# A hybrid decoder layer on eight cores: the split copies of the transposed attention weights move ahead of the next unit's sigmoids and scans

## The chip, the cores and the metric

The kernel runs on all 8 cores of one Trainium2 chip, in one launch. Each core computes 256 of the 2048 tokens of the output, with no exchange between cores: a core projects the keys and values of all the tokens before its own again. The metric is the time of the slowest core in device microseconds (us), as the median of several runs. The profiled execution of each kernel is one further run.

## The reference, cut to what matters

One layer: a mixer (four groups of multi-scale causal pooling beside eight heads of stick-breaking attention, both from one input projection, joined by one output projection), then a gated MLP with a causal depthwise convolution, each with RMSNorm before and after. What matters here is the attention:

```python
z = jnp.einsum('bhqd,bhkd->bhqk', qi, kf) * scale
causal = key_pos[None, :] < q_pos[:, None]
log_1m_beta = jnp.where(causal, jax.nn.log_sigmoid(-z), 0.0)
stick = lax.cumsum(log_1m_beta, axis=3, reverse=True) - log_1m_beta
a = jnp.where(causal, jnp.exp(jax.nn.log_sigmoid(z) + stick), 0.0)
return jnp.einsum('bhqk,bhkd->bhqd', a, vf)
```

The weight of a key is sigmoid(z) times the product of 1 - sigmoid(z) over all keys between it and the query. All is in float32.

## The kernel before, in words

**Split numbers.** TensorE multiplies float32 values that are split into a high part, rounded to the matmul's narrower float type, and a low part, the rest. ScalarE makes the high part by a copy into that type; VectorE or GpSimd makes the low part by subtracting the copy from the source. Products take two or three passes over the parts.

**Units and groups.** A core goes backwards over the tokens in 8 groups of 256 keys, its own 256 tokens first (group 0). A unit is one step of attention: the two heads of a pair against 256 keys for 128 of the core's queries (a 128 x 512 tile). Per group there are 4 pairs times 2 query blocks, and, from group 1 on, one narrow unit for two extra "halo" tokens of all heads: 71 units. In group 0 the first query block sees only 128 keys.

**What one unit does.** `scores` (TensorE, L1538 and L1542; halo L1528) writes z into one of two PSUM tiles `z_ps`. `sigmoids` (ScalarE, L663 and L664) writes `beta` = sigmoid(z) to SBUF and overwrites z with sigmoid(-z). `scan` (VectorE, L995) runs two multiplying scans over the keys, one per head, into `stick`. `weigh` (GpSimd, L1310) multiplies `beta` and `stick` into `weight` and passes the carry to the next group. `turn` (TensorE, L1561; halo L1555) transposes `weight` into one of two PSUM tiles `wT_ps`. `high_weight` (ScalarE, L678; halo L672) copies `wT_ps` into the high half of `wT`, and `low_weight` (VectorE, L1008; halo L1003) writes `wT_ps` minus that copy into the low half; the subtraction reads one tile in PSUM and one in SBUF. `weigh_values` (TensorE, L1583; halo L1574), after the second query block of a pair, multiplies both halves with the values of the group, and `add_output` (VectorE, L1028) adds the result to `o_acc`.

**The order of the work.** Each engine runs its own instruction stream, written out as one loop over 74 steps (`for i, (s, j, work) in enumerate(steps)`), with semaphores between them. In step i

- TensorE does `scores(i)`, `turn(i - 2)`, `weigh_values` of unit i - 3 if that closes a pair, and then the step's `work`: a part of the projection of the next group's values ("V", 1 or 2 blocks of products per step), its keys ("K", one pair), or in the tail of the mixer the pool branch: "U" pool inputs (L1484), "G" pool products (L1492), "WP" output products (L1512). All of these go through the helper at L1415 to L1417.
- ScalarE first does the high parts of what the previous step's work made (values L632, keys L640 and L641, pool L715 and L716), then `sigmoids(i)`, then `high_weight(i - 2)`, then high parts of new x (L600; of the core's own x L604), squares, pool and output weights (L616, L692).
- VectorE first takes what the previous step's work made (keys L947, then their low parts L954; values L937; pool L1046 and L1050), then `scan(i)`, then `low_weight(i - 2)`, `add_output`, and then the means of the pool branch (L1037, L1039) and low parts of the core's own x (L906), of pool weights (L899) and of output weights (L1059).
- GpSimd does `weigh(i)`, then low parts of x (L1293), and in the tail the running sums of the pool branch (L1331).

The waits that tie the unit's steps together: `scores(u)` waits for `scan(u - 2)` (its `z_ps` is free then), `sigmoids(u)` for `scores(u)` and for the multiply of u - 2 (its `beta` is free then), `scan(u)` for both sigmoids, `weigh(u)` for the scan, `turn(u)` for the multiply and for `low_weight(u - 2)`, `high_weight(u)` for `turn(u)`, `low_weight(u)` for `high_weight(u)`, `weigh_values(v)` for the `low_weight` of its closing unit. A wait holds up everything behind it in its engine's stream. The sigmoids of a halo unit also wait for a sum that VectorE makes ahead of its scan (L980).

DMA goes out from SP alone, in a stream of its own, behind semaphores that say when a buffer is free.

Of the kernel before, what the change touches and what calls it, by code (L numbers as in the profile page):

```python
# [62 lines left out]
def build(nc, a, out):  # L63
# [28 lines left out]
    n_units = len(units)  # L92
# [8 lines left out]
    def value_of(u):  # L101

        return value_at[min(c for c in closing if c >= u)]
# [43 lines left out]
    def values_end(item):  # L147
        return item[0] == "V" and item[2] == len(value_parts[item[1]]) - 1
# [23 lines left out]
    with stack:  # L172
# [293 lines left out]
        with nc.Block() as block:  # L466
# [123 lines left out]
            def _(act):  # L590
# [75 lines left out]
                def high_weight(u):  # L666
                    g, p, t, w = units[u]
                    act.wait_ge(turned, u + 1)
                    if p is None:
                        if g >= 2:  # L670
                            act.wait_ge(values_done, halo_values[g - 2] + 1)
                        act.activation(haloT[:, :, :, 0, :], wT_ps[u % 2][:, 0:blocks * 2 * heads].rearrange("p (b h j) -> p b h j", b=blocks, j=HALO),  # L672
                                       ACT.Copy).then_inc(hi_done, 1)
                        return
                    i = pair_count[value_of(u)]
                    if i >= 2:
                        act.wait_ge(values_done, pair_values[i - 2] + 1)
                    act.activation(*wT_views(u, 0), ACT.Copy).then_inc(hi_done, 1)  # L678

                def wT_views(u, part):  # L680
                    g, p, t, w = units[u]
                    dst = wT[pair_count[value_of(u)] % 2].rearrange("p (e b) s q -> p e b s q", e=2)
                    nb = w // P
                    return (dst[:, :, 0:nb, part, t * P:(t + 1) * P],
                            wT_ps[u % 2].rearrange("p (e b q) -> p e b q", e=2, b=blocks)[:, :, 0:nb, :])
# [32 lines left out]
                def root_of(dst, src, width, wait, count, sem):  # L718
                    act.wait_ge(wait, count)
                    act.activation(dst[:, :], src, ACT.Sqrt, scale=1.0 / width, bias=eps[:, 0:1]).then_inc(sem, 1)  # L720
# [36 lines left out]
                for i, (s, j, work) in enumerate(steps):  # L757
                    for item in steps[i - 1][2] if i else []:
                        if values_end(item):
                            high_v(item[1])  # L760
                        elif item[0] == "K":
                            high_k(item[1], item[2])
                        elif item[0] == "G":
                            pooled_parts(item[1])
                        elif item[0] == "WP":
                            take_pooled(item[1])
                        elif item[0] == "SSP":
                            root_of(rp_b, bank_at[use_of[item]][:, 0:own], d_pool, pj_ready, use_of[item] + 1, pool_root)
                    if i < n_units:
                        sigmoids(i)  # L770
                    for b in queries_at(i):
                        high_queries(b)
                    if i == 0:
                        high_x(kc - 1)
                    if 0 <= i - 2 < n_units:
                        high_weight(i - 2)
                    for part in x_splits(s, j):
                        high_x(part)
                    for tile in squares_at(s, j):
                        squares(tile)  # L780
                    if roots_at(s, j):
                        root(*roots_at(s, j))
                    for b in wu_at(s, j):
                        high_u(b)
                    for b in wo_at(s, j):
                        high_o(b)
                    if s == n_sub and j in finish_at:
                        turn_half(finish_at[j])
                    if s == n_sub and j - 1 in finish_at:
                        high_heads(finish_at[j - 1])  # L790
# [98 lines left out]
            def _(dve):  # L889
# [163 lines left out]
                def invert(tile, wait, count, sem):  # L1053
                    dve.wait_ge(wait, count)
                    dve.reciprocal(tile[:, :], tile[:, :]).then_inc(sem, 1)
# [72 lines left out]
                for i, (s, j, work) in enumerate(steps):  # L1128
                    for item in steps[i - 1][2] if i else []:
                        if values_end(item):  # L1130
                            low_v(item[1])
                        elif item[0] == "R":
                            take_spread(item[1])
                        elif item[0] == "K":
                            take_k(item[1], item[2])
                            low_k(item[1], item[2])
                        elif item[0] == "U":
                            take_u(item[1])
                        elif item[0] == "G":
                            take_group(item[1])  # L1140
                        elif item[0] == "SSP":
                            invert(rp_b, pool_root, 1, rp_done)
                    if i < n_units:
                        scan(i)
                    for b in queries_at(i):
                        take_q(b)
                    for b in queries_at(i):
                        low_queries(b)
                        if b == n_q - 1:
                            halo_queries()  # L1150
                    if 0 <= i - 2 < n_units:
                        low_weight(i - 2)
                    if i - 3 in value_at:
                        add_output(value_at[i - 3])
                    if roots_at(s, j):
                        reciprocals(root_index[roots_at(s, j)[0]])
                    if 2 <= s < n_sub and j == 2:
                        spread(s)
                    if s == n_sub and MEANS_ON_POOL < j <= n_u:
                        mean(j - 1)  # L1160
                    if s == n_sub - 1:
                        for part in x_splits(s, j):
                            low_own(part)
                    for b in wu_at(s, j):
                        low_u(b)
                    for b in wo_at(s, j):
                        low_o(b)
                    if s == n_sub and j in finish_at:
                        join_half(finish_at[j])
                    if s == n_sub and j - 1 in finish_at:  # L1170
                        low_heads(finish_at[j - 1])
# [10 lines left out]
                for b in range(kc):  # L1182
# [8 lines left out]
                    elif b in FOLD_AFTER:  # L1191

                        i = FOLD_AFTER.index(b)
# [51 lines left out]
                for j in range(n_ff):  # L1245
# [16 lines left out]
                    if j % 3 == 0 and 0 < j <= 3 * 2 * blocks:  # L1262
                        i = j // 3 - 1
# [522 lines left out]
```

## Time and profile before

| | us |
|---|---|
| median of 3 runs | 627.87 (626.13 to 628.16) |
| the profiled execution | 626.56 |
| its span, slowest core (core 5) | 624.8 |
| spans of the 8 cores | 617.4 to 624.8 |

| engine | busy us | share of the span |
|---|---|---|
| TensorE, matmul (PE) | 562.2 | 90% |
| TensorE, weight load (PEld) | 522.2 | 84% |
| VectorE (DVE) | 440.7 | 71% |
| ScalarE (ACT) | 369.4 | 59% |
| GpSimd (POOL) | 223.8 | 36% |

The span runs from the first to the last instruction of the slowest core. PE is a stream of matmuls whose ends are modelled and overlap; PEld loads weights beside it. L12 is line 12 of the kernel. A name as `wT<-wT_ps,wT` reads "writes `wT` from `wT_ps` and `wT`", buffer numbers left out. An idle time is named with what released the engine after it. The attention described above lies between about 60 and 390 us of the span.

### The profile page before, as it was taken

The numbers are of one execution on the slowest core, as the hardware profiler recorded it, in microseconds if no ns is written. First come the engines' busy times: TensorE is split into PE (matmuls) and PEld (weight loads), VectorE is DVE, ScalarE is ACT, GpSimd is POOL, SyncE is SP. The second block draws the span as 40 slices with busy tenths as digits, with TensorE's granted clock in tenths as the row PEclk, the third lists the DMA queues.
The fourth block names the chain that finished last, engine by engine and source line by source line (L and its number), as shares of the span: only waits on it lengthen the run. The fifth ranks groups of instructions, "written<-read, shape, count | busy, mean of one in ns | idle before, by whom it ended". The sixth has DMA issues, their size and how long they took to land.

```text
span 624.8 us, 10774 instructions; the slowest of 8 cores (617.4 to 624.8 us)
## 1 busy us (share of the span) xinstructions
PE 562.2 (90%) x3900; PEld 522.2 (84%) x3900; DVE 440.7 (71%) x730; ACT 369.4 (59%) x685; POOL 223.8 (36%) x334
## 2 busy tenths in 40 slices
PE   3979899999999999999998888845899999999996
PEld 2778698898988989889888888844899999998885
DVE  2466765777667776677678889887898877773444
ACT  4584667556675566755455667553676666663433
POOL 2002344426244362443225754462044433441000
PEclk9998899999999999999998989979899999999999
DMA  5961133102311033120034012623766655553511
GB/s 162 262 231 52 34 120 101 35 2 86 118 35 36 2 97 106 36 71 1 2 105 153 20 61 74 221 99 96 275 209 196 192 182 176 195 174 125 184 58 67
DMA packets 30323, 69.43 MB, mean 111 GB/s; under 512 B 2752, under 2 KB 13248, under 8 KB 30272
## 3 DMA queue, kind: packets, MB, share of 16 engines
q1 hardware_dynamic: 30272, 68.76, 34.5%
q8 instruction: 31, 0.51, 0.3%
q14 instruction: 20, 0.16, 0.1%
HBM read 67.70 MB, written 1.05 MB: 110 GB/s over the span
## 4 chain that ended last, share of the span: by engine, by line
PE 32%; DVE 11%; ACT 3%; issue 2%; DMA 1%; POOL 1%; DVEq 0%; ACTq 0%; POOLq 0%
PE pj_ps L1694 5%; PE z_ps L1694 5%; PE pj_ps L1415 3%; PE pj_ps L1416 3%; PE pj_ps L1417 3%; PE wT_ps L1415 2%; PE wT_ps L1416 2%; PE wT_ps L1417 2%; PE o_ps L1415 2%; PE o_ps L1417 2%; PE o_ps L1416 2%; DVE stick L995 2%; DVE wo_lo L1059 1%; DVE mix L1201 1%; DMA wo_f<-in_w_out 1%
## 5 line engine op out<-in xcount | busy, mean ns | idle before, releaser
L1310 POOL TENSOR_TENSOR weight<-beta,stick 128x512 f32<-128x512 f32 (+2 forms) x71 | 72.6, 1023 | 174.4 <-DVE stick L995 93.4
L995 DVE TENSOR_TENSOR_SCAN stick<-z_ps,carry,beta 128x256 f32<-128x256 f32 (+1 forms) x128 | 86.8, 719 | 21.5 <-ACT z_ps L664 21.1
L1415 PE MATMUL pj_ps<-x_hi,wk_hi 128*128 128x256 f32 x224 | 65.1, 291 | 0.0
L1399 POOL TENSOR_TENSOR f_f<-conv,conv 128x256 f32<-128x256 f32 x22 | 31.5, 1432 | 89.1 <-ACT conv L870 55.0
L1416 PE MATMUL pj_ps<-x_lo,wk_hi 128*128 128x256 f32 x224 | 63.3, 283 | 0.0
L1417 PE MATMUL pj_ps<-x_hi,wk_lo 128*128 128x256 f32 x224 | 63.3, 283 | 0.0
L1415 PE MATMUL pj_ps<-wv_hi,x_hi 128*128 128x512 f32 x128 | 52.9, 414 | 11.3 <-DVE wv_lo L893 11.3
L1293 POOL TENSOR_TENSOR x_lo<-x_f,x_hi 128x512 fp32r<-128x512 f32 (+2 forms) x32 | 38.8, 1213 | 53.9 <-ACT x_hi L600 53.9
L1583 PE MATMUL o_ps<-wT,v_both 128*128 128x256 f32 (+1 forms) x256 | 39.5, 298 | 14.2 <-DVE wT L1008 14.2
L663 ACT ACTIVATE beta<-z_ps 128x512 f32<-128x512 f32 (+1 forms) x64 | 37.4, 584 | 24.0 <-PE z_ps L1542 23.2
L1417 PE MATMUL pj_ps<-wv_hi,x_lo 128*128 128x512 f32 x128 | 51.5, 403 | 0.0
L1416 PE MATMUL pj_ps<-wv_lo,x_hi 128*128 128x512 f32 x128 | 51.4, 401 | 0.0
L1583 PEld LDWEIGHTS o_ps<-wT,v_both 128*128 128x128 f32 x256 | 33.2, 194 | 18.1 <-DVE wT L1008 17.8
L954 DVE TENSOR_TENSOR k_both<-kst,k_both 64x256 fp32r<-64x256 f32 x64 | 26.9, 420 | 28.2 <-ACT k_both L641 27.7
L640 ACT ACTIVATE k_both<-kst 64x256 fp32r<-64x256 f32 x32 | 13.3, 416 | 55.3 <-DVE kst L947 55.3
L805 ACT ACTIVATE up_hi<-up_f 128x1024 fp32r<-128x1024 f32 x30 | 31.7, 1056 | 19.8 <-PE wT_ps L1417 10.9
L1416 PEld LDWEIGHTS pj_ps<-x_lo,wk_hi 128*128 128x128 f32 x224 | 42.9, 192 | 0.0
L1415 PEld LDWEIGHTS pj_ps<-x_hi,wk_hi 128*128 128x128 f32 x224 | 42.9, 191 | 0.1
L1417 PEld LDWEIGHTS pj_ps<-x_hi,wk_lo 128*128 128x128 f32 x224 | 42.9, 191 | 0.0
L1008 DVE TENSOR_TENSOR wT<-wT_ps,wT 128x512 fp32r<-128x512 f32 (+1 forms) x64 | 41.4, 647 | 0.0
L1561 PE MATMUL wT_ps<-const_f,weight 128*128 128x128 f32 x248 | 38.6, 278 | 1.1 <-DVE qst L964 1.1
L1078 DVE TENSOR_TENSOR up_lo<-up_f,up_hi 128x1024 fp32r<-128x1024 f32 x26 | 32.1, 1235 | 8.8 <-ACT up_hi L805 8.6
(296 smaller groups left out, 1873.5 us busy)
## 6 DMA issues: line engine op xcount, KB each, us to landing
up_f<-in_w_up SPq DMA_DIRECT2D x30, 512.0 KB, 4.2
xn<-in_x_rows SPq DMA_DIRECT2D x14, 512.0 KB, 3.4
mix<-in_w_up SPq DMA_DIRECT2D x14, 512.0 KB, 3.9
up_f<-in_w_down SPq DMA_DIRECT2D x14, 512.0 KB, 3.5
x_f<-in_xT SPq DMA_DIRECT2D x24, 256.0 KB, 2.7
wo_f<-in_w_out SPq DMA_DIRECT2D x16, 256.0 KB, 2.9
mix<-in_w_down SPq DMA_DIRECT2D x6, 512.0 KB, 3.4
w_st<-in_w_v SPq DMA_DIRECT2D x8, 256.0 KB, 7.6
```

What stands on the lines that cost most here:

```text
L663: act.activation(unit_view(beta[u % 2], u, 0, w), z, ACT.Sigmoid, scale=scale)
L995: last = dve.tensor_tensor_scan(stick[u % 2][rows, e, SUB - w:SUB][:, ::-1], rest[:, ::-1], beta[u % 2][rows, e, 0:w], start, ALU.mult, AL ...
L1008: dve.tensor_tensor(dst[:, :, 0:nb, 1, at], wT_ps[u % 2].rearrange("p (e b q) -> p e b q", e=2, b=blocks)[:, :, 0:nb, :], as_f32(dst[:, :, ...
L1078: dve.tensor_tensor(up_lo[q % 4][:, :, :], staged(q), as_f32(up_hi[q % 4][:, :, :]), ALU.subtract).then_inc(up_rest(q)[0], 1)
L1293: pool.tensor_tensor(lo, x_f[i % 2][:, :, 0:width], as_f32(hi), ALU.subtract).then_inc(x_lo_done, 1)
L1310: pool.tensor_tensor(unit_view(weight[u % 2], u, 0, w), unit_view(beta[u % 2], u, 0, w), unit_view(stick[u % 2], u, SUB - w + 1, w), ALU.m ...
L1415: pe.matmul(bank, w_hi, m_hi, start=first, stop=False)
L1416: pe.matmul(bank, w_hi, m_lo, start=False, stop=False)
L1417: return pe.matmul(bank, w_lo, m_hi, start=False, stop=last)
L1561: m = pe.transpose(wT_ps[u % 2][:, at:at + P], weight[u % 2][:, e, b * P:(b + 1) * P], ident)
L1583: m = pe.matmul(o_ps[v % 2][:, e * SUB + first:(e + 1) * SUB], v_both[g % 2][:, b, 2 * p + e, :, :], slot[:, e * blocks + b, part, first:] ...
L1694: return pe.matmul((pj_all, z_all)[t][:, cs], f[:, k, t * P:(t + 1) * P], down_part(own_w, ring_w, k)[:, cs], start=(k == 0 and x == 0), s ...
```

## The change

On ScalarE, `high_weight(i - 2)` moves from behind `sigmoids(i)` (and the queries and one piece of x of the first steps) to ahead of them. On VectorE, `low_weight(i - 2)` moves from behind `scan(i)` (and the queries of the first two steps) to ahead of it. The functions themselves, their waits and everything on TensorE, GpSimd and SP stay as they are.

```diff
@@ ScalarE, the loop over steps
                             root_of(rp_b, bank_at[use_of[item]][:, 0:own], d_pool, pj_ready, use_of[item] + 1, pool_root)
+                    if 0 <= i - 2 < n_units:
+                        high_weight(i - 2)
                     if i < n_units:
                         sigmoids(i)
                     for b in queries_at(i):
                         high_queries(b)
                     if i == 0:
                         high_x(kc - 1)
-                    if 0 <= i - 2 < n_units:
-                        high_weight(i - 2)
                     for part in x_splits(s, j):
                         high_x(part)
@@ VectorE, the loop over steps
                             invert(rp_b, pool_root, 1, rp_done)
+                    if 0 <= i - 2 < n_units:
+                        low_weight(i - 2)
                     if i < n_units:
                         scan(i)
                     for b in queries_at(i):
...
                         if b == n_q - 1:
                             halo_queries()
-                    if 0 <= i - 2 < n_units:
-                        low_weight(i - 2)
                     if i - 3 in value_at:
                         add_output(value_at[i - 3])
```

## Rows read from the trace of the kernel before

**Rows 1.** TensorE's waits, us, times, longest; 60:100, 100:300, 300:340 and 340:390 us.

```profile
PE o_ps L1583 <- DVE wT L1008: 1.5, 3, 1.0
PE z_ps L1538 <- DVE stick L995: 1.0, 1, 1.0
...
PE o_ps L1583 <- DVE wT L1008: 6.4, 10, 0.9
...
PE o_ps L1583 <- DVE wT L1008: 3.8, 2, 2.4
...
PE o_ps L1583 <- DVE wT L1008: 2.4, 2, 1.5
```

**Rows 2.** Busy times of two stretches: PE, PEld, DVE, ACT, POOL, PEclk, DMA share, GB/s.

```profile
100.00:300.00 200.00, 193.57 (x1384) 180.13 (x1383) 141.48 (x261) 123.90 (x239) 83.58 (x160) 1.00 0.16 51
300.00:340.00 40.00, 36.10 (x265) 34.08 (x265) 31.36 (x57) 23.70 (x46) 12.39 (x24) 0.96 0.29 93
```

**Rows 3.** Timeline 187.6 to 195.2 us, engine by engine: start, length, instruction, idle before.

```profile
188.16 0.60 PE L1561 MATMUL wT_ps<-const_f,weight 128*128 128x128 f32 x4
...
190.55 0.29 PE L1555 MATMUL wT_ps<-const_f,weight 16*128 16x16 f32 x2
191.71 1.21 PE L1583 MATMUL o_ps<-wT,v_both 128*128 128x256 f32 x8 [0.87 <-DVE wT L1008]
...
194.62 0.60 PE L1561 MATMUL wT_ps<-const_f,weight 128*128 128x128 f32 x4
...
188.35 0.60 ACT L663 ACTIVATE beta<-z_ps 128x512 f32<-128x512 f32 x1 [0.54 <-PE z_ps L1542]
...
189.36 0.59 ACT L678 ACTIVATE wT<-wT_ps 128x512 fp32r<-128x512 f32 x1
...
189.69 1.38 DVE L995 TENSOR_TENSOR_SCAN stick<-z_ps,carry,beta 128x256 f32<-128x256 f32 x2
191.00 0.66 DVE L1008 TENSOR_TENSOR wT<-wT_ps,wT 128x512 fp32r<-128x512 f32 x1
...
191.21 1.09 POOL L1310 TENSOR_TENSOR weight<-beta,stick 128x512 f32<-128x512 f32 x1 [1.58 <-issue]
```

**Rows 4.** Timeline 322 to 326.5 us, a step with keys: ScalarE, VectorE, GpSimd.

```profile
322.32 0.60 ACT L664 ACTIVATE z_ps<-z_ps 128x512 f32<-128x512 f32 x1
...
321.83 0.85 DVE L954 TENSOR_TENSOR k_both<-kst,k_both 64x256 fp32r<-64x256 f32 x2 [0.91 <-ACT k_both L641]
322.95 1.39 DVE L995 TENSOR_TENSOR_SCAN stick<-z_ps,carry,beta 128x256 f32<-128x256 f32 x2 [0.27 <-ACT z_ps L664]
324.25 0.67 DVE L1008 TENSOR_TENSOR wT<-wT_ps,wT 128x512 fp32r<-128x512 f32 x1
324.84 1.44 DVE L906 SCALAR_TENSOR_TENSOR xo_lo<-x_f,cols,xo_hi 128x274 fp32r<-128x274 f32 x2
...
324.47 1.09 POOL L1310 TENSOR_TENSOR weight<-beta,stick 128x512 f32<-128x512 f32 x1 [4.97 <-DVE stick L995]
```

**Rows 5.** The `wu_lo` tile (ns least/median/most), then the timelines around 336 us.

```profile
L899 DVE TENSOR_TENSOR wu_lo<-wu_f,wu_hi x2: 1214/1214/1215, 319.4 to 340.8; 128x1024 fp32r<-128x1024 f32 x2
...
336.28 1.80 DVE L899 TENSOR_TENSOR wu_lo<-xn,wu_hi 128x1024 fp32r<-128x1024 f32 x1
...
336.42 1.69 PE L1583 MATMUL o_ps<-wT,v_both 128*128 128x256 f32 x8 [2.40 <-DVE wT L1008]
338.23 0.57 PE L1415 MATMUL pj_ps<-xo_hi,wu_hi 128*128 128x274 f32 x1
```

**Rows 6.** Timelines of the tail, 353 to 379 us: one row of VectorE, three of TensorE.

```profile
355.70 1.00 DVE L1037 TENSOR_TENSOR run<-run,shares 128x258 f32<-128x258 f32 x1
...
357.27 0.67 PE L1492 MATMUL pj_ps<-pooled,w_pool 128*128 128x258 f32 x1 [0.23 <-issue]
...
366.80 0.39 PE L1415 MATMUL pj_ps<-mp_hi,wo_hi 128*128 128x258 f32 x1 [1.75 <-DVE mp_lo L1050]
...
377.46 1.22 PE L1583 MATMUL o_ps<-wT,v_both 128*128 128x256 f32 x8 [0.89 <-DVE wT L1008]
```

## The prediction

> **What bounds the kernel now.** I read the waits of TensorE first, by stretches of the mixer [rows 1]. The reader is to see one name there: TensorE, ahead of its value products (L1583), waits for VectorE's `wT` (L1008, the low half of the transposed weights). That is 1.5 us between 60 and 100 us, 6.4 us in ten waits between 100 and 300, 3.8 in two waits to 340, 2.4 in two waits to 390: 14.1 us in all, on a span of 624.8. Then the busy times [rows 2]: between 100 and 300 us TensorE is busy 193.57 of 200 us at a granted clock of 1.00, VectorE 141.48; what is missing from TensorE's 200 is about those ten waits. So here TensorE sets the pace, and a wait removed is time removed. From 300 to 340 VectorE is busy 31.36 of 40 us, and there the question is open.
>
> Then the timeline of one such wait [rows 3], in group 3. TensorE turns unit 27 from 188.16 to 188.76. ScalarE copies the result only at 189.36, since the sigmoids of unit 29 stand ahead of it (from 188.35). VectorE subtracts only at 191.00, since the scans of unit 29 stand ahead of that (from 189.69). The subtraction ends at 191.66 and TensorE, free since 190.84, starts its products at 191.71. The weights were turned 2.9 us before they were used, and most of that was queueing.
>
> **The change, part by part.** Nothing is added or removed: the copies and the subtractions of 69 of the 71 units (all but the last two) change place with the sigmoids and scans of a unit two later. No DMA, and nothing on SP or POOL, is moved past. What is new is a wait: the copy waits for the turn of unit i-2, which TensorE issues behind the scores of unit i. Behind that wait now stand ScalarE's sigmoids, behind them the scans, GpSimd's multiply and, two units later, the next turn.
>
> *The low half comes earlier.* In the place of [rows 3]: copy at 188.81 (0.05 us behind the turn, the hand-off seen from 191.66 to 191.71), to 189.40; VectorE is free for it at about 189.70, behind the work it had ahead of the scans, and ends the subtraction at 190.36. TensorE is free at 190.84, so this wait goes whole.
>
> *The scans come later.* A copy sets ScalarE's next instruction back by 0.5: from 188.35 to 189.36 it starts two [rows 3]. The second sigmoid takes 0.60 and the scans follow it by 0.03 [rows 4]. Sigmoids of unit 29: 189.31 to 190.41 instead of from 188.35; scans from 190.44 to 191.83 instead of to 191.07; the multiply follows 0.14 behind the scans' end and takes 1.09 [rows 3], so it ends at 193.06 instead of 192.30. TensorE turns unit 29 at 194.62, which without the 0.87 us wait is 193.75. It has 0.69 us to spare. The loop from one turn to the turn two units on thus takes 193.06 - 188.16 = 4.9 us, and TensorE's own work between them, without the wait, 5.6. This is the tightest place of a group, since the two value steps in it hold a single block of products each; the other steps hold more.
>
> *100 to 300 us.* Ten waits, two in each of five groups: one as above, and one behind key steps. In a key step the subtraction will end 1.6 us earlier (323.34 for 324.92, worked out below), more than the longest of these waits, 0.9. All go: -6.4 us [rows 1]. Bounds: -6.4, and -5.0 if a part comes back as waits for the turn.
>
> *60 to 100 us.* Three waits, 1.5 us. TensorE also waits 1.0 for scans there [rows 1], and a subtraction put ahead of those scans lengthens that. The first group's tiles are up to half as wide, so I take -1.0, bounds -1.5 and 0.
>
> *300 to 340 us.* Here I take nothing of the 3.8 us. The second wait ends at 336.42, but the next product, the first pool input, starts at 338.23 [rows 5], just when VectorE has finished the subtraction it needs (336.28 + 1.80 = 338.08). VectorE does scan, then `wT`, then this, whatever their order, so the wait would only move behind the value products. The two orders cost VectorE the same in themselves. Now it does keys from 321.83 to 322.68, waits for the sigmoids, scans from 322.95 to 324.34, `wT` from 324.25, and its next work starts at 324.84 [rows 4]. After: keys to 322.68, `wT` (its copy long ended) to 323.34, and the sigmoids, 0.5 later, let the scans run from 323.45 to 324.84. Same end.
>
> But what stands beside GpSimd's multiply changes. Scan ended at 324.34, the multiply ran from 324.47 to 325.56, and VectorE did `wT` beside it in 0.67, about the 0.66 of [rows 3], and then two `xo_lo` in 1.44 [rows 4]; the second block of pool weights took 1.80 beside a multiply, where the same shape takes 1.21 elsewhere [rows 5]. An operation with both inputs in SBUF is held up by the multiply; `wT`, which reads PSUM, is not, and now it covers the first half microsecond. After the change the exposed operation follows the scan directly. Bounds per unit: +0.65 (the length of `wT`, the cover lost) and -0.6 (VectorE is first, GpSimd waits instead; the 1.80 becomes 1.21). Some four units from 57 to 61 have this. I take two of them at +0.35, +0.7 in all, since where another PSUM operation stands between, the cover stays; bounds -0.6 and +2.6.
>
> The Trainium skill (SBUF — State Buffer, "Who interferes with whom") speaks against the change here: a VectorE instruction with two SBUF inputs shares a read port with GpSimd and the second to issue blocks fully, one with a single SBUF input doesn't. By that rule alone the sum of this stretch would be its upper bound; the trace's 1.80 against 1.21 agrees with the rule in kind.
>
> *340 to 390 us.* VectorE and GpSimd pace the pool branch. The pool product at 357.27 waits for VectorE's mean, which begins at 355.70, behind a scan and a `wT` [rows 6]. By the working of [rows 3] the sigmoids start 1 us later, of which `wT`, gone ahead of the scan, gives 0.6 back: the mean starts about 0.4 later, and the out products that wait 1.75 us for `mp_lo` at 366.80 get that. So the wait of 1.5 us for `wT` [rows 1], ahead of the mean's product, is worth nothing, and +0.3 stands in its place. The wait of 0.89 at 377.46 is again of the first kind: -0.9. Together -0.6; bounds -1.5 and +1.5.
>
> *Sum:* -1.0 - 6.4 + 0.7 - 0.6 = **-7.3 us**. With all the lower bounds it is -10.0, with all the upper ones -0.9. The profiled execution took 626.56 us (span 624.8), so 619.3 by its own time; the median of the runs, 627.87, is 1.3 above it, and I forecast from the median: **620.6 us**. The later stages hang on the mixer's end and shift with it.
>
> **Rivals.**
>
> *The cover is lost everywhere VectorE paces.* All four units of 57 to 61 and about three of the tail pay 0.65 in full: 4.6 us instead of the 0.7 and 0.3 counted, so -7.3 + 3.6 = -3.7: 624.2 us. For it: 1.80 against 1.21 [rows 5]. Against: between scan and the exposed work there often stands an operation that reads PSUM. The port rule cited above is this rival's.
>
> *The loop of two units decides; slower.* Turn, copy, sigmoids, scans, multiply and turn again are one loop now, and the copy and the turn are new in it. By rows it takes 4.9 us against TensorE's 5.6. Place: the two short value steps of each of six groups. Each microsecond beyond 5.6 costs 6 us; the gain is used up at 5.6 + 7.3/6 = 6.8. At 7.5, 11.4 us are lost against 7.3 gained: 632.0 us. For it: every hand-off between four engines is in the loop, and GpSimd has halves of x to make between multiplies. Against: it would need 2.6 us that no row shows, and the sigmoids already waited for the multiply of two units ago.
>
> *No change.* The low half isn't what ends those waits, or the time is handed back before the mixer's end. Then 627.9 us. For it: the 3.8 us at 300 to 340 are of that kind. Against: in [rows 3] the products start 0.05 us after the subtraction ends, and between 100 and 300 us TensorE has nothing else to wait for.
>
> **How the numbers follow.** The forecast (-9.5 to -5 us) gets 0.68, more than that 0.04, the first rival 0.14, no change 0.08, the slower rival 0.06. The sum's own range is 618.4 to 622.9; to hold the time 8 times in 10 I go to 617.6 below and, through the first rival, to 625.6 above; no change and the slower rival stay outside. About 0.3% (1.9 us) is what a measurement of this kernel can tell from no change. Faster by more takes the forecast and nearly all of the first rival: 0.84. Same: 0.09. Slower: 0.07.
>
> **What would show it.** Right: TensorE's waits for `wT` between 100 and 300 us are gone or under 1 us, no wait for scans or multiplies (ahead of L1538, L1561) has come in their place, and in group 3 the turn of unit 29 starts within 0.3 us of its score products' end. The first pool input still starts when its low weights end, with a wait for them of 1.5 us or more ahead of it. VectorE's `wT` ends ahead of the scan, and the operation behind a scan is the one that is now long or makes GpSimd long. Wrong: the ten waits stay, or turns wait for the multiply; or they go and the mixer's end still doesn't move.

## The result and the profile after

The changed kernel takes 620.55 us (median of 6 runs), the one before 627.58 in the same comparison: a ratio of 0.9881, 95% interval 0.9855 to 0.9907, or 7.5 us less (5.8 to 9.1). The medians here and in the table below hold slow runs, in which some cores show a lower granted clock (two of the changed kernel's six; most runs of e5 to e8, whose times and ratios therefore say little), the ratios leave slow runs out, and the stages of e5 to e8 are those of the two, one, six and three cores that kept the clock. The profiled execution's span is 617.3 us, again on core 5; it was 624.8.

TensorE's waits of the changed kernel, in the four stretches of [rows 1] (us, times, longest):

```profile
PE z_ps L1538 <- DVE stick L995: 2.9, 1, 2.9
...
PE o_ps L1583 <- DVE wT L1008: 0.2, 1, 0.2
...
PE pj_ps L1415 <- DVE xo_lo L906: 2.0, 1, 2.0
PE pj_ps L1415 <- DVE wu_lo L899: 1.0, 2, 0.6
PE o_ps L1583 <- DVE wT L1008: 0.9, 2, 0.6
...
PE pj_ps L1492 <- issue: 1.8, 1, 1.8
PE pj_ps L1415 <- ACT mixp L696: 0.9, 1, 0.9
...
PE o_ps L1583 <- DVE wT L1008: 0.4, 1, 0.4
```

The ten waits between 100 and 300 us are gone but for 0.2 us, and none for scans or multiplies has come in their place. Behind 300 us the waits for `wT` shrank as well, but others stand there now: for `xo_lo`, and for ScalarE's `mixp`.

The place of [rows 3], in the timeline of the changed kernel (start, length, instruction, idle before):

```profile
186.92 0.60 PE L1561 MATMUL wT_ps<-const_f,weight 128*128 128x128 f32 x4
187.55 0.60 ACT L678 ACTIVATE wT<-wT_ps 128x512 fp32r<-128x512 f32 x1 [1.05 <-PE wT_ps L1561]
188.05 0.59 ACT L663 ACTIVATE beta<-z_ps 128x512 f32<-128x512 f32 x1
188.53 0.60 ACT L664 ACTIVATE z_ps<-z_ps 128x512 f32<-128x512 f32 x1
189.00 0.67 DVE L1008 TENSOR_TENSOR wT<-wT_ps,wT 128x512 fp32r<-128x512 f32 x1
189.60 1.37 DVE L995 TENSOR_TENSOR_SCAN stick<-z_ps,carry,beta 128x256 f32<-128x256 f32 x2
189.72 1.21 PE L1583 MATMUL o_ps<-wT,v_both 128*128 128x256 f32 x8
191.10 1.09 POOL L1310 TENSOR_TENSOR weight<-beta,stick 128x512 f32<-128x512 f32 x1 [2.18 <-issue]
...
192.51 0.28 PE L1542 MATMUL z_ps<-k_both,q_lo 128*128 128x256 f32 x1
192.64 0.60 PE L1561 MATMUL wT_ps<-const_f,weight 128*128 128x128 f32 x4
```

The copy follows the turn by 0.03 us, the subtraction is done at 189.67, and the products start at 189.72. The multiply of unit 29 ends at 192.19 and its turn starts at 192.64, straight behind the last score product: 0.45 us to spare. The scans do not start when the sigmoids end (189.13) but 0.47 us later, behind VectorE's subtraction. VectorE came to it late: the work ahead of it (L921, which spreads a column of statistics over `rb`) took 1.82 us, to 189.07, where it took 1.22 in the kernel before; the prediction had counted on VectorE some 0.6 us earlier.

Medians of whole runs tell 1 us badly, but between fixed points on TensorE the cores of most kernels agree within 0.2 us up to the second pool input. In the tail behind it they differ by up to 2 us. I cut the mixer at four points: the first halo scores (L1528), the halo scores of unit 55, the first product of the second pool input (L1415, `xo_hi,wu_hi`), the attention's first output product (`ma_hi,wo_hi`; the expectations below call it the first turned attention output). In the kernel before, core 5 (the third point, 338.23, is in [rows 5]):

```profile
104.91 0.76 PE L1528 MATMUL z_ps<-k_both,hq 128*128 128x256 f32 x5
...
299.23 0.88 PE L1528 MATMUL z_ps<-k_both,hq 128*128 128x256 f32 x6
...
388.31 0.47 PE L1415 MATMUL wT_ps<-ma_hi,wo_hi 128*128 128x258 f32 x1
```

And after it, core 5:

```profile
106.69 0.88 PE L1528 MATMUL z_ps<-k_both,hq 128*128 128x256 f32 x6
...
293.33 0.88 PE L1528 MATMUL z_ps<-k_both,hq 128*128 128x256 f32 x6
...
332.94 0.36 PE L1415 MATMUL pj_ps<-xo_hi,wu_hi 128*128 128x274 f32 x1 [0.60 <-DVE wu_lo L899]
...
382.88 0.47 PE L1415 MATMUL wT_ps<-ma_hi,wo_hi 128*128 128x258 f32 x1
```

So the **groups** took 194.32 us and take 186.64; the way **to the pool input** took 39.00 and takes 39.61; the **tail** 50.08 and 49.94. Behind the tail the two kernels take 234.7 and 234.9 us in the mean of the cores, which differ by up to 3 us. The same stages for all kernels, medians of the cores (lines of the test kernels' own traces, below, are numbered up to four higher or lower):

| kernel | groups | to the pool input | tail | time, us | ratio to before (95%) |
|---|---|---|---|---|---|
| before | 194.32 | 39.01 | 49.68 | 627.58 | |
| the change | 186.63 | 39.61 | 49.94 | 620.55 | 0.9881 (0.9855 to 0.9907) |
| e1_early | 186.63 | 39.03 | 49.62 | 619.95 | 0.9864 (0.9844 to 0.9885) |
| e2_late | 194.30 | 39.62 | 50.34 | 629.68 | 1.001 (0.9995 to 1.0024) |
| e3_ten | 186.30 | 39.00 | 49.22 | 619.78 | 0.9876 (0.985 to 0.9903) |
| e4_loop | 187.64 | 39.59 | 50.86 | 624.57 | 0.9927 (0.9909 to 0.9945) |
| e5_loop30 | 203.0 | 39.61 | 50.8 | 655.69 | 1.0353 (1.0149 to 1.0557) |
| e6_act | 205.7 | 41.3 | 50.2 | 655.24 | 1.0261 (1.0075 to 1.0446) |
| e7_dve | 192.13 | 42.12 | 50.1 | 642.13 | 1.0124 (0.9959 to 1.029) |
| e8_join | 186.63 | 39.61 | 49.7 | 634.86 | 0.9998 (0.9861 to 1.0135) |
| e9_one_new | 186.61 | 36.29 | 49.49 | 616.39 | 0.9806 (0.9785 to 0.9827) |
| e10_one_old | 194.39 | 36.94 | 49.63 | 625.62 | 0.9936 (0.991 to 0.9963) |
| e11_eleven | 186.31 | 39.03 | 50.15 | 619.81 | 0.986 (0.9837 to 0.9883) |
| e12_best | 186.30 | 39.01 | 49.58 | 620.67 | 0.9875 (0.9854 to 0.9896) |

Kernels with one and the same order in the tail differ there: 49.22 to 49.68 us with the old one (before, e1_early, e3_ten), 49.94 to 50.86 with the new one (the change, e2_late, e4_loop). A smaller difference of two tails is not told by these medians alone.

### The profile page after: what moved, and what is told of

Read it like the earlier page. It is cut to its first block, busy times and chain, and to the rows that moved or that the text cites. A ratio compares the mean times of both kernels' runs of the same rounds, so it can differ in the third digit from the quotient of the medians.

```text
span 617.3 us, 10774 instructions; the slowest of 8 cores (611.5 to 617.3 us)
## 1 busy us (share of the span) xinstructions
PE 563.1 (91%) x3900; PEld 525.9 (85%) x3900; DVE 446.7 (72%) x730; ACT 368.2 (60%) x685; POOL 227.0 (37%) x334
## 4 chain that ended last, share of the span: by engine, by line
PE 32%; DVE 10%; issue 4%; ACT 2%; POOL 2%; DVEq 0%; ACTq 0%; POOLq 0%
PE pj_ps L1694 5%; PE z_ps L1694 5%; PE wT_ps L1415 3%; PE wT_ps L1417 3%; PE wT_ps L1416 3%; PE o_ps L1415 2%; PE pj_ps L1415 2%; PE o_ps L1416 2%; PE o_ps L1417 2%; PE pj_ps L1417 2%; PE pj_ps L1416 2%; DVE stick L995 2%; POOL mixp L1366 1%; DVE xo_lo L906 1%; DVE wo_lo L1059 1%
## 5 line engine op out<-in xcount | busy, mean ns | idle before, releaser
L1310 POOL TENSOR_TENSOR weight<-beta,stick 128x512 f32<-128x512 f32 (+2 forms) x71 | 74.9, 1054 | 167.1 <-issue 106.9
L1415 PE MATMUL pj_ps<-x_hi,wk_hi 128*128 128x256 f32 x224 | 66.2, 296 | 0.5 <-DVE v_both L937 0.5
L1415 PE MATMUL pj_ps<-wv_hi,x_hi 128*128 128x512 f32 x128 | 52.6, 411 | 11.9 <-DVE wv_lo L893 11.9
L678 ACT ACTIVATE wT<-wT_ps 128x512 fp32r<-128x512 f32 (+1 forms) x64 | 37.4, 585 | 34.7 <-PE wT_ps L1561 33.8
L1008 DVE TENSOR_TENSOR wT<-wT_ps,wT 128x512 fp32r<-128x512 f32 (+1 forms) x64 | 42.8, 669 | 12.4 <-ACT wT L678 11.4
L1416 PE MATMUL pj_ps<-wv_lo,x_hi 128*128 128x512 f32 x128 | 50.8, 397 | 0.0
L1415 PEld LDWEIGHTS pj_ps<-x_hi,wk_hi 128*128 128x128 f32 x224 | 43.9, 196 | 0.7 <-DVE v_both L937 0.7
L1415 PEld LDWEIGHTS pj_ps<-wv_hi,x_hi 128*128 128x128 f32 x128 | 24.6, 192 | 16.3 <-issue 12.2
```

The source lines that it names most:

```text
L1008: dve.tensor_tensor(dst[:, :, 0:nb, 1, at], wT_ps[u % 2].rearrange("p (e b q) -> p e b q", e=2, b=blocks)[:, :, 0:nb, :], as_f32(dst[:, :, ...
L1310: pool.tensor_tensor(unit_view(weight[u % 2], u, 0, w), unit_view(beta[u % 2], u, 0, w), unit_view(stick[u % 2], u, SUB - w + 1, w), ALU.m ...
L1415: pe.matmul(bank, w_hi, m_hi, start=first, stop=False)
L1416: pe.matmul(bank, w_hi, m_lo, start=False, stop=False)
```

## The experiments

**Where the gain is.** The new order for the early steps alone, and for the late ones alone:

```diff
+                    if 0 <= i - 2 < n_units and (i < 55):
+                        high_weight(i - 2)
                     if i < n_units:
                         sigmoids(i)
...
-                    if 0 <= i - 2 < n_units:
+                    if 0 <= i - 2 < n_units and not (i < 55):
                         high_weight(i - 2)
```

The same on VectorE; the second kernel has `(i >= 55)`.

> The new order for units' steps up to 54 alone, the old one from step 55 on. Stretches are taken on TensorE: from the first halo scores to the scores of unit 55 (194.3 us before, 186.6 with the whole change), from there to the second pool input (39.0 and 39.6), from there to the first turn of the attention's output (50.1 and 50.0). Theory: the gain is made in the five groups, and the later steps pay for the order about what they gain: 186.6, 39.0 and 50.1, in all within 1 us of the whole change, 620.0 us (619 to 621). Rival, the late steps gain too and something else hides it: 186.6, 39.0 and then 51 or more, 621.5 us or above.

> The old order up to step 54, the new one from step 55 on. Theory: the first stretch stays at 194.3 us with all ten waits, the stretch to the second pool input is 39.6, the one behind it 50.0: as before or 0.5 us slower, 627.5 to 628.5 us. Rival, the waits of 3.8 and 2.4 us that the old order shows in these steps were worth something: 39.0 or less in the second stretch and 48 in the third, 625 us or less. Rival, the lost cover is the whole price: the second stretch over 41 us, 629.5 us or more.

The theory holds to 0.1 us in the first two stages of both kernels: of the three stages the groups alone gain, and the late steps cost 0.6 us on the way to the pool input and gain nothing in the tail. The late order alone measures 1.001, no change within its interval.

**Which steps.** The condition is now `(i in (11, 16, 20, 25, 29, 34, 38, 43, 47, 52))`, the ten steps whose `wT` ended a wait.

> The new order at ten steps alone: those in which the ten waits between 100 and 300 us ended (two for each of five groups). Theory: these ten are the whole gain, and each is worth about 0.15 us more than its listed idle time, since the matmul ahead of a wait is listed with an end that lies beyond the start of the next one. Then the stretch from the first halo scores to the scores of unit 55 is 186.6 us, as with the whole change, and the time 619.5 to 621 us. Rival, listed idle time is true and the other 1.3 us come from the other steps: 187.9 us, and 621.5 us or more.

The groups take 186.30 us, no wait is listed in them, and the rival (187.9) falls. The ten steps are all of the gain in the groups, and the other steps cost 0.3 us of it. Ten waits listed with 6.4 us were worth 8.0.

**How much the loop has to spare.** Short ScalarE operations between the copy and the sigmoids, ten in each of five places, then thirty:

```diff
                         high_weight(i - 2)
+                    if i in (11, 20, 29, 38, 47):
+                        for r in range(4 + 10 * (i // 9 - 1), 14 + 10 * (i // 9 - 1)):
+                            act.activation(unused[:, r:r + 1], eps[:, :], ACT.Copy)
                     if i < n_units:
                         sigmoids(i)
```

> The whole change, and ten short ScalarE operations (128x1, 0.2 us each, 2.0 us in all) between the copy and the sigmoids in the first short value step of each of five groups. It measures the slope of the loop turn, copy, sigmoids, scans, multiply, turn. Loop theory (the rival of the prediction that made it slower): the loop has 0.4 to 0.6 us to spare, so each place pays 1.4 to 1.6 us as a wait of the turns for the multiply: the stretch from the first halo scores to the scores of unit 55 grows from 186.6 to 193.6 or 194.6 us, 627.5 to 628.5 us in all. Against it, the loop is not on the path and buffers give it more room: 186.6 to 188 us, 620.5 to 622 us.

The dose was mistaken: the ten operations were issued 0.093 us apart and set the sigmoids back by 0.92 us only. The groups grew by 1.0, 0.2 for each place, so ScalarE had 0.72 us to spare: part of it the 0.47 us for which the scans stood behind the subtraction anyway, the rest room at the turn. The timeline (core 1) shows what the turn now follows by 0.05 us, GpSimd's multiply, which ends at 191.62:

```profile
186.98 1.03 ACT L773 ACTIVATE unused<-eps 128x1 f32<-128x1 f32 x10
...
190.53 1.09 POOL L1313 TENSOR_TENSOR weight<-beta,stick 128x512 f32<-128x512 f32 x1 [2.68 <-issue]
...
191.67 0.66 PE L1564 MATMUL wT_ps<-const_f,weight 128*128 128x128 f32 x4
```

The second dose:

> As the run with ten short ScalarE operations, but thirty in each of the five places. The ten were issued 0.095 us apart and set the sigmoids back by 0.92 us, not 2.0; the stretch from the first halo scores to the scores of unit 55 grew by 1.0 us, from 186.6 to 187.6, 0.2 for each place. Loop theory: the loop has 0.7 us to spare and pays in full beyond that, so twenty more operations (1.89 us) cost 1.89 us in each place: 9.4 us more, 197.1 us in that stretch, and 630 to 632 us in all. Rival, buffers leave room and the 0.2 came from something else on ScalarE: 191 us or less, 625 us or less.

203.0 us, so the rival falls, but that is 6 more than the theory gave, and 16.4 more than the whole change. TensorE's waits in the groups (core 0):

```profile
PE z_ps L1541 <- DVE stick L998: 5.6, 5, 1.3
PE wT_ps L1564 <- POOL weight L1313: 2.4, 5, 0.5
```

Ten waits of 8.0 us in all, with 0.16 us added to each (as in the ten steps: 8.0 for a listed 6.4), make 9.6 of the 16.4 us. The rest goes with the clock. Busy times around one of the five places (columns as in [rows 2]; the last three are PEclk, DMA share and GB/s):

```profile
194.00:196.00 2.00, 0.95 (x5) 0.42 (x3) 1.44 (x3) 2.00 (x6) 0.00 (x0) 1.00 0.00 0
196.00:198.00 2.00, 1.50 (x12) 1.30 (x12) 1.88 (x4) 1.37 (x4) 1.91 (x3) 1.00 0.00 0
198.00:200.00 2.00, 2.00 (x17) 2.00 (x17) 2.00 (x5) 1.51 (x3) 1.92 (x5) 0.84 0.21 71
200.00:202.00 2.00, 2.00 (x11) 2.00 (x10) 1.92 (x6) 0.00 (x0) 0.53 (x2) 0.50 0.18 60
202.00:204.00 2.00, 2.00 (x16) 2.00 (x15) 0.00 (x0) 0.00 (x0) 0.82 (x3) 0.81 0.01 4
```

TensorE stood still for 1.06 and 0.49 us, and from about 199.4 to 202.8 us it was granted half its clock, 1.2 for 2.4 GHz: 1.7 us of its time. Four of the five places show this: 6.8 us, which is what was missing.

**Both halves are needed.** The new order on ScalarE alone (VectorE's two lines stay where they were):

> The new order on ScalarE alone; VectorE subtracts behind its scans, as before. Theory: the wait ahead of the value products is set by VectorE's queue, and an early copy does nothing but set the sigmoids and scans back, so the low half ends 0.5 to 0.8 us later than before and each of the ten waits grows by that: 199 to 202 us from the first halo scores to the scores of unit 55 (194.3 before), 632.5 to 636 us in all. Rival, the late copy was the larger part of the wait: 192 us or less, 626 us or less.

Worse than expected, 205.7 us (core 6): fifteen waits for `wT` where there were ten, 16.8 us, up to 1.6. An early copy behind which VectorE doesn't move only sets the scans back. Then the new order on VectorE alone:

```diff
+                    if 0 <= i - 2 < n_units and (i < n_units and units[i][1] is None):
+                        high_weight(i - 2)
                     if i < n_units:
                         sigmoids(i)
```

> The new order on VectorE alone (on ScalarE only ahead of the halo units' sigmoids, where VectorE would otherwise wait for ever). VectorE now waits for a copy that still stands behind the sigmoids, and the scans wait with it. Theory: in the five groups the low half ends at 190.66 in the place of rows 3, still ahead of TensorE's 190.84, and the scans are about 1 us late of which TensorE's loop has most to spare: 186.6 to 187.6 us from the first halo scores to the scores of unit 55. Where VectorE paces, each scan is late by the copy, about 0.6 us for some four or five units: 41.5 to 42.5 us from the scores of unit 55 to the second pool input (39.6 with the whole change). In all 622 to 625 us. Rival, ScalarE's half of the change is superfluous: 39.6 us there, 620.5 us in all.

The later stage came as expected (42.12), the groups did not: 192.13 us. The short steps lose their wait, but each key step keeps one of 0.83 us (core 0):

```profile
173.03 0.59 ACT L664 ACTIVATE z_ps<-z_ps 128x512 f32<-128x512 f32 x1
173.55 0.59 ACT L678 ACTIVATE wT<-wT_ps 128x512 fp32r<-128x512 f32 x1
174.17 0.69 DVE L1010 TENSOR_TENSOR wT<-wT_ps,wT 128x512 fp32r<-128x512 f32 x1 [0.77 <-ACT wT L678]
174.78 1.38 DVE L997 TENSOR_TENSOR_SCAN stick<-z_ps,carry,beta 128x256 f32<-128x256 f32 x2
174.91 1.21 PE L1585 MATMUL o_ps<-wT,v_both 128*128 128x256 f32 x8 [0.83 <-DVE wT L1010]
```

The copy waits behind sigmoids that run late there, and VectorE stands idle for it. I had worked the step of [rows 3] only, where the copy is early enough.

**The lost cover.** In the changed kernel the operation behind the scan stands beside GpSimd's multiply, on core 5 from unit 58 on:

```profile
312.49 1.76 DVE L906 SCALAR_TENSOR_TENSOR xo_lo<-x_f,cols,xo_hi 128x274 fp32r<-128x274 f32 x2
...
316.62 0.85 DVE L954 TENSOR_TENSOR k_both<-kst,k_both 64x256 fp32r<-64x256 f32 x2 [0.91 <-ACT k_both L641]
317.51 0.69 DVE L1008 TENSOR_TENSOR wT<-wT_ps,wT 128x512 fp32r<-128x512 f32 x1
318.23 1.39 DVE L995 TENSOR_TENSOR_SCAN stick<-z_ps,carry,beta 128x256 f32<-128x256 f32 x2
319.53 1.73 DVE L906 SCALAR_TENSOR_TENSOR xo_lo<-x_f,cols,xo_hi 128x274 fp32r<-128x274 f32 x2
...
331.59 1.20 DVE L899 TENSOR_TENSOR wu_lo<-xn,wu_hi 128x1024 fp32r<-128x1024 f32 x1
...
331.81 1.93 POOL L1310 TENSOR_TENSOR weight<-beta,stick 128x512 f32<-128x512 f32 x1 [4.33 <-issue]
```

Against [rows 4, 5]: pairs of `xo_lo` up to 1.76 us, `wu_lo` back from 1.80 to 1.20, and the multiply up from 1.09 to 1.93, since VectorE came first. On core 1 all of `xo_lo` in this stage grew from 5.19 to 6.68 us. The same rows show that the later sigmoids cost nothing in such a step: from the end of the keys to the start of `xo_lo` VectorE took 2.16 us before (322.68 to 324.84 in [rows 4]) and takes 2.06 now (317.47 to 319.53), without a wait for the sigmoids; the other three steps with keys give 2.15 to 2.16 and 2.05 to 2.06. The test takes the second input away, which leaves these low halves out of the computation:

```diff
-                    dve.tensor_tensor(lo[:, :, :], f, as_f32(hi[:, :, :]), ALU.subtract).then_inc(wu_lo_done, 1)
+                    dve.tensor_copy(lo[:, :, :], f).then_inc(wu_lo_done, 1)
...
-                        last = dve.scalar_tensor_tensor(out=lo[:, c, :], in0=x_f[i % 2][:, c, 0:width], scalar=column(col_pre + (2 * i + c) % kc),
-                                                        in1=as_f32(hi[:, c, :]), op0=ALU.mult, op1=ALU.subtract)
+                        last = dve.tensor_copy(lo[:, c, :], x_f[i % 2][:, c, 0:width])
```

> The whole change, with the low halves of the core's own x and of the pool branch's weights left out of the computation: in their place VectorE copies the input, an instruction with one SBUF input where there were two. With the same in the old order it isolates the lost cover. Cover theory: the 0.6 us from the scores of unit 55 to the second pool input (39.6 against 39.0) are these instructions standing beside GpSimd's multiply; with one input they take the same time in both places, so the two orders differ by 0.2 us or less in that stretch, and no GpSimd multiply takes over 1.2 us in it. Rival, the 0.6 us are the later sigmoids and scans: the new order stays 0.5 to 0.7 us longer. The stretch of the groups is as with the whole change, 186.6 us.

> The kernel before with the low halves of the core's own x and of the pool branch's weights left out of the computation in the same way (copies of the input in their place): the partner of the run before. Cover theory: within 0.2 us of its partner from the scores of unit 55 to the second pool input. Rival: 0.5 to 0.7 us shorter than its partner there. The stretch of the groups is as before, 194.3 us.

The new order is no longer 0.6 us longer to the pool input but 0.65 shorter (36.29 against 36.94, the old one's cores between 36.67 and 37.56). So the rival falls, as the rows above already had it. But half of my expectation falls too, which said that the two orders differ by 0.2 us or less and no multiply takes over 1.2: copies with one SBUF input are held up as well, and so is a multiply. In the new order (core 1):

```profile
305.04 1.42 DVE L906 CAST xo_lo<-x_f 128x274 fp32r<-128x274 f32 x2
...
311.21 0.49 DVE L906 CAST xo_lo<-x_f 128x274 fp32r<-128x274 f32 x2
...
321.90 1.40 POOL L1309 TENSOR_TENSOR weight<-beta,stick 128x512 f32<-128x512 f32 x1 [4.33 <-issue]
```

Two casts take 0.49 us when they go first and 1.42 behind a multiply's start. The pair of kernels made these operations shorter as a whole, so that how much of the 1.25 us between the two differences is the cover, and how much their length, stays open.

**The tail.** The changed kernel, core 5, around the place of the wait of 0.89 us in [rows 6]:

```profile
371.75 2.16 DVE L1059 TENSOR_TENSOR wo_lo<-wo_f,wo_hi 128x512 fp32r<-128x512 f32 x2
371.97 1.40 POOL L1310 TENSOR_TENSOR weight<-beta,stick 128x512 f32<-128x512 f32 x1 [2.03 <-issue]
...
373.84 0.85 DVE L1065 TENSOR_TENSOR a_f<-o_acc,turned_half 64x258 f32<-64x258 f32 x2
374.72 0.51 ACT L710 ACTIVATE ma_hi<-a_f,cols 128x258 fp32r<-128x258 f32 x1 [0.97 <-DVE a_f L1065]
375.56 1.28 ACT L720 ACT_TABLE_LOAD   x1
...
377.23 0.65 ACT L696 ACTIVATE mixp<-pj_ps 128x258 f32<-128x258 f32 x2
...
377.66 0.39 PE L1415 MATMUL pj_ps<-mp_hi,wo_hi 128*128 128x258 f32 x1 [0.85 <-ACT mixp L696]
```

Read upward from the wait: TensorE waits for a copy, the copy stands behind a table load, that behind a half which waits for VectorE's join, and the join behind 2.16 us of output weights beside the multiply. TensorE came to this place earlier and VectorE did not. The output weights are hardly the reason: the same pair took 1.88 us in the kernel before (at 377.33), so it is 0.28 us longer and not the 0.9 of the expectation below. The first test puts the join first:

```diff
-                    for b in wo_at(s, j):
-                        low_o(b)
                     if s == n_sub and j in finish_at:
                         join_half(finish_at[j])
                     if s == n_sub and j - 1 in finish_at:
                         low_heads(finish_at[j - 1])
+                    for b in wo_at(s, j):
+                        low_o(b)
```

> The whole change, and on VectorE the joining of the attention's halves ahead of the low half of the output weights in the tail's steps, where it stood behind. Theory: the 0.89 us that the tail should have gained were given back since VectorE's low half of the output weights, now beside GpSimd's multiply and 0.9 us longer, makes the join late, then ScalarE's high half and its table load, then the copy for which TensorE waits 0.85 us. With the join first that wait goes: 49.0 to 49.2 us from the second pool input to the first turned attention output (49.9 with the whole change), 619.7 us in all. Rival, the output weights are what is short: waits for their low half come, 50 us or more there, 620.5 us or more.

The wait for `mixp` is gone, but 0.2 us is all that this gives (49.7 us on two of the three cores, 51.8 on the third; the expectation said 49.0 to 49.2). In its place a wait for `wT` has grown, from 0.4 to 1.1 us, a little later (core 3):

```profile
371.36 1.76 DVE L1055 RECIPROCAL rp_b<-rp_b 128x258 f32<-128x258 f32 x1
373.03 0.63 DVE L1008 TENSOR_TENSOR wT<-wT_ps,wT 128x512 fp32r<-128x512 f32 x1
...
373.71 1.21 PE L1583 MATMUL o_ps<-wT,v_both 128*128 128x256 f32 x8 [1.12 <-DVE wT L1008]
```

Then the step of the 0.89 us wait alone, with the ten:

> The new order at the ten steps and at step 70, in which the 0.89 us wait ahead of unit 68's products ends. Theory: that wait goes, and is handed back as in the whole change, by a late join, a late table load and a wait for the mixed pool part, since the scan and the multiply of unit 70 and what stands beside it are as there: 49.0 to 49.9 us from the second pool input to the first turned attention output, no better than the 49.1 of the ten steps alone. Rival, the loss comes from the other late steps: 48.1 us there.

The wait goes and the tail takes 50.15 us, a little beyond what the theory gave: 0.9 longer than with the ten alone, 0.5 longer than in the kernel before, which has the same tail as the ten. On all eight cores TensorE waits 1.0 us for `mixp` instead, and then 0.4 for `wT`. At this step the new order costs at least what it was to bring. Last, the kernel meant to beat both, step 70 with the join first and `wT` of unit 70 ahead of the reciprocal:

```diff
                 for i, (s, j, work) in enumerate(steps):
+                    if i == 72:
+                        low_weight(70)
                     for item in steps[i - 1][2] if i else []:
```

> The ten steps and step 70, the join ahead of the output weights' low half, and the low half of unit 70's weights ahead of the pool branch's reciprocal (1.75 us), which had it wait 1.1 us when the join alone was moved. Theory: with the join early and the reciprocal behind, nothing hands the 0.9 us back: 48.0 to 48.4 us from the second pool input to the first turned attention output, 186.3 and 39.0 us ahead of it, 618.5 to 619.5 us in all. Rival, VectorE is the bound of that stretch, whatever its order: 49 us or more there, as with the ten steps alone, 619.8 us.

49.58 us and 620.67: the rival's numbers. The waits for `wT` of unit 68 and for `mixp` are gone, and yet the tail is not shorter than in the kernels with the old order there. On three cores TensorE waits 1.8 us for VectorE's `mp_lo`, but so it does on three with the ten alone. Behind the tail this kernel takes 236.4 us (median of the cores), where the change takes 234.7 and the ten alone 235.1. What bounds the tail in the end is not settled. The best stages together are those of the ten steps alone, 274.5 us against the change's 276.2, but no comparison of times tells the two apart (0.9876 and 0.9881, each uncertain by 0.0026).

## Why the prediction came out as it did

The forecast was 620.6 us, the result 620.55. That they meet within 0.1 us is luck: the six runs of the changed kernel go from 618.5 to 663.4 us, and the ratio puts the gain at 7.5 us, known to within 1.7. The main term had the right mechanism; not all the terms were right.

- **60 to 100 us, -1.0.** From the first scores to the first halo scores the medians of eight cores are 44.9 to 46.0 us in six kernels with the old order there, 43.9 to 44.7 in four with the new one: about -1.0, though the cores of one kernel scatter by up to 3, and the two kernels compared here differ by 0.2 only (44.9 and 44.7). The wait for scans grew as the prediction feared, by 0.4 us: it is 0.9 to 1.0 or 2.5 to 2.6 us on a core in the old order, 1.3 or 2.9 in the new. Core 5, in the rows above, went from the lower of these values to the higher, for a reason that no run shows.
- **100 to 300 us, -6.4.** The mechanism is the predicted one; the size was off, -7.7. The step that failed took the listed idle time as the worth of a wait and made it the lower bound. A matmul is listed with an end that lies beyond the start of the next (in the timeline above, 192.51 + 0.28 against 192.64), and idle time is counted from that end. The ten steps gave 8.0 us for a listed 6.4, the six waits of e7_dve cost 5.5 for 4.4, the fifteen of e6_act 19.1 for 16.8: 0.15 to 0.18 us more for each wait. That the whole change gives 7.7 and not 8.0 is the price of the order in the other steps.
- **300 to 340 us, +0.7.** +0.6. The three waits' shrinking was worth little, as said, and operations behind scans are the ones that grew: three pairs of `xo_lo`, not two (by 0.60, 0.29 and 0.53 us on core 5), with 0.6 us back from `wu_lo`. Two things were wrong in it. What I called the first pool input is the second: the first begins some 8.5 us earlier, and its last blocks now wait 2.0 us for `xo_lo`. And the forecast wait of 1.5 us or more for the low weights is 0.6 on core 5, 1.4 on five others. The Trainium skill (SBUF — State Buffer, "Who interferes with whom") says that copies and casts, too, can run in a mode that takes the ports shared with GpSimd. The casts of 1.42 against 0.49 us agree, and my shorter version of the rule, that one SBUF input is free of this, does not hold for them.
- **340 to 390 us, -0.6.** +0.25 (49.68 to 49.94), no more than such medians differ by themselves, but not the gain. The step that failed is "again of the first kind: -0.9" for the wait at 377.46. I had shown for the groups that TensorE paces, and for the tail that VectorE and GpSimd do, and yet took TensorE's wait in the tail at its full length. Step 70 alone shows the reverse sign, +0.5 to +0.9. That the other wait, of 1.5 us, is worth nothing held: 1.8 us stand ahead of a pool product instead (L1492 in the waits above, 0.2 in [rows 6]). And the 0.6 us that VectorE won at `wu_lo` went again here: its next block takes 1.80 us in the changed kernel (at 335.54), 1.21 before (at 340.84, the later one in the first line of [rows 5]).

The stages add up to -7.9, the sum was -7.3. That these are close is partly luck: the sum had 1.3 us too little for the groups and 0.85 too much for the tail.

**The rivals.** *The cover lost everywhere* fell in its size, 3.6 us over the forecast where the late steps cost 0.85 in all, but its mechanism is at work. *The loop of two units*: that the change has room in it was right, the working of the room was not. The prediction had 0.69 us to spare, with the sigmoids setting the start of the scans. The first dose gave 0.72 for ScalarE, close by luck: in the changed kernel VectorE holds the scans for 0.47 us more, and the loop takes 5.3 us (186.92 to 192.19), not 4.9, with 0.45 to spare. The rival's price is real: with 2.8 us more on ScalarE the groups lose 16.4 us against the change, more than it brought; 9.6 of them are waits (the prediction had 11.4 for a loop of 7.5 us), 6.8 the clock. *No change* fell: the ten waits went and nothing returned them.

## What to carry to other kernels

Two operations in two queues, one of which waits for the other, are moved together or not at all: of the two halves here, one alone lengthened the waits and the other kept those of the key steps. Take a wait of TensorE at its listed length only in a stretch where TensorE paces, and add what the modelled ends hide; where another engine paces, ask which of its instructions comes next, as the join and the reciprocal did here one after the other. An operation that looks like mere delay ahead of another can be the cover that keeps it clear of GpSimd.

## What the runs showed of the hardware

- A hole of 1.06 and one of 0.49 us in TensorE's work, 1.2 us apart, were followed by 3.4 us at half clock in four places of five (e5_loop30). Fifteen single holes of up to 1.6 us in e6_act were not: core 6 was granted 1.00 from 105 to 311 us. What makes the difference is not settled.
- Half clock can cost nothing where another engine paces: in the changed kernel core 5 was granted 0.50 for most of 353 to 363 us and core 1 for some 3 us there, and both took 49.95 us for the tail. It is not free everywhere in that stage: in e2_late, with the same order there, the four cores granted 0.97 over the tail took 49.9 to 50.0 us, the four granted 0.87 took 50.7 to 51.0. Which of the two is the cause of the other is not shown.
- Of a VectorE subtraction with both inputs in SBUF and a GpSimd multiply that started within 0.4 us of each other, the later one was held: `wu_lo` 1.80 and the multiply 1.09 before, 1.20 and 1.93 after.
- Ten ScalarE copies of one column, listed with 0.19 to 0.2 us each, were issued 0.093 us apart: the listed time of a short operation is not what it takes from the queue.
